# Moving the rope angle reduction and two weight splits from VectorE to GpSimd

**Profile.** One profiled execution on the slowest core, in us unless ns is written; L12 is line 12 of the kernel. 1 busy time (PEld: TensorE's weight loads), 2 busy tenths in 40 slices (PEclk: granted clock), 3 DMA queues, 4 the chain that ended last, 5 costly groups with the idle time before them and its releaser, 6 DMA issues. The chain is left out here.

```text
span 1571.6 us, 21098 instructions
## 1 busy us (share of the span) xinstructions
PE 1537.0 (98%) x8052; PEld 1295.7 (82%) x8052; DVE 835.0 (53%) x1372; ACT 672.5 (43%) x842; POOL 46.8 (3%) x40
## 2 busy tenths in 40 slices
PE   5999999999999999999999999999999999999998
PEld 4888888888888888888888878888788878788887
DVE  6646565554637364667823664256435654543523
ACT  6647465655656564635232342333223234411211
POOL 2000000000000000012000000000000000000000
PEclk9999999999999999999999999999999999999999
DMA  5121211111111111123211221122122223233601
GB/s 211 41 68 54 68 53 44 51 66 53 67 53 67 50 57 53 53 81 84 77 52 44 54 68 56 54 54 54 55 57 65 54 76 117 90 124 105 245 37 81
DMA packets 33892, 113.73 MB, mean 72 GB/s; under 512 B 5338, under 2 KB 5788, under 8 KB 33820
## 3 DMA queue, kind: packets, MB, share of 16 engines
q1 hardware_dynamic: 33828, 112.82, 22.2%
HBM read 81.77 MB, written 18.45 MB: 64 GB/s over the span
## 5 line engine op out<-in xcount | busy, mean ns | idle before, releaser
L617 PE MATMUL z_ps<-h_hi,w_hi 128*128 128x512 f32 x1392 | 559.0, 402 | 0.0
L619 PE MATMUL z_ps<-h_hi,w_lo 128*128 128x512 f32 x1392 | 550.7, 396 | 0.0
L618 PE MATMUL z_ps<-h_lo,w_hi 128*128 128x512 f32 x1392 | 550.7, 396 | 0.0
L619 PEld LDWEIGHTS z_ps<-h_hi,w_lo 128*128 128x128 f32 x1392 | 262.8, 189 | 61.8
L617 PEld LDWEIGHTS z_ps<-h_hi,w_hi 128*128 128x128 f32 x1392 | 263.3, 189 | 57.4 <-issue 0.7
L618 PEld LDWEIGHTS z_ps<-h_lo,w_hi 128*128 128x128 f32 x1392 | 263.3, 189 | 56.7
L1206 DVE TENSOR_TENSOR w_lo<-w_stage,w_hi 128x1024 fp32r<-128x1024 f32 x89 | 110.1, 1237 | 275.8 <-ACT w_hi L947 275.5
L955 ACT ACTIVATE zz<-z_ps 128x512 f32<-128x512 f32 x48 | 28.7, 599 | 213.4 <-PE z_ps L619 139.0
L955 ACT ACT_TABLE_LOAD x61 | 78.3, 1283 | 77.3 <-PE z_ps L619 76.6
L947 ACT ACTIVATE w_hi<-w_stage 128x1024 fp32r<-128x1024 f32 x89 | 93.7, 1053 | 0.4
L782 PE MATMUL pc<-pt,vb 128*128 128x128 f32 x560 | 76.9, 278 | 0.7 <-ACT pt L1113 0.7
(11 more groups left out here) (248 smaller groups left out, 2249.2 us busy)
## 6 DMA issues: line engine op xcount, KB each, us to landing
w_stage<-w_in SPq DMA_DIRECT2D x88, 512.0 KB, 3.4
z_swap<-zz SPq DMA_DIRECT2D x96, 128.0 KB, 2.3
gate_d<-gate SPq DMA_DIRECT2D x16, 512.0 KB, 3.7
x_in<-x SPq DMA_DIRECT2D x8, 512.0 KB, 7.3
o_a_d<-o_a SPq DMA_DIRECT2D x8, 512.0 KB, 4.8
w_stage<-w_a SPq DMA_DIRECT2D x8, 512.0 KB, 3.3
cos_t<-gate_d SPq DMA_DIRECT2D x8, 512.0 KB, 3.3
sin_t<-gate_d SPq DMA_DIRECT2D x8, 512.0 KB, 3.9
```

The source lines that it names most:

```text
L617: nc.tensor.matmul(z_ps[hf][:], w_hi[s][:, k, :], h_hi[:, k, t], start=k == 0, stop=False)
L618: nc.tensor.matmul(z_ps[hf][:], w_hi[s][:, k, :], h_lo[:, k, t], start=False, stop=False)
L619: last = nc.tensor.matmul(z_ps[hf][:], w_lo[s][:, k, :], h_hi[:, k, t], start=False, stop=k == KT - 1)
```

**Starting point.**

- median of 3 runs: 1571.76 us (1571.35 to 1573.34)
- the profiled execution: its own time, its span: 1573.34 us, 1571.6 us
- TensorE busy: 1537.0 us, 98% of the span
- VectorE busy: 835.0 us, 53%
- ScalarE busy: 672.5 us, 43%
- GpSimd busy: 46.8 us, 3%
- TensorE waited for x_in of VectorE, in all: 16.6 us, in 2 waits

**Reference program.**

```python
h = rmsnorm(x, norm_w)
z = h @ w_in                       # 88 column chunks of 128
# branch A, 8 heads: chunkwise recurrence S_t = diag(f_t) S_(t-1) + k_t v_t^T, o_t = S_t^T q_t
# branch B, 4 pairs of heads, 3 groups (window, dilation): q and k are rotated first:
inv_freq = ROPE_THETA ** (-jnp.arange(0, dim, 2) / dim)
ang = positions[..., None] * inv_freq
cos, sin = jnp.cos(ang), jnp.sin(ang)
# merge
merged = sigmoid(gates_a) * (o_a @ w_branch_a) + sigmoid(gates_b) * (o_b @ w_branch_b)
out = rmsnorm(x + merged @ w_out, final_norm_w)
```

**Patch.** The 16 dependent steps that reduce the rope angles leave VectorE (where they stood in slots 0 to 3 of the first pair) and become 22 steps on GpSimd: 2 ahead of the mask preparation, 20 behind it, each waiting for the one before. The fused multiply and add of VectorE becomes a multiply and an add there, with a further tile between. The tiles of the steps are others: `turns` and `less` lie on `o_sq` and `o_a`, and the positions are loaded into `vt`. GpSimd also forms `w_lo` of chunks 0 and 1, which VectorE did between the scaling of `x_in` and the `h_lo` splits. The memset of `shift` goes ahead of the masks. ScalarE runs the two Sin calls ahead of the attention slots instead of in slot 3, and waits for the rope steps in the first head (before `vt` is written) and in slot 2 of each later head (before `o_sq` is written).

```diff
--- before.py
+++ after.py
@@ -136,9 +136,6 @@
         mask_b = place("mask_b", [P, 4 * P], bf16)
         ident_b = place("ident_b", [P, P], bf16)
         sel = place("sel", [P, 2, P], f32r)
-        turns_at = top[0]
-        turns = place("turns", [P, SEQ])
-        top[0] = turns_at
         shift = place("shift", [P, SEQ], f32r)
         x_ss = place("x_ss", [P, NB])
         warm = place("warm", [P, 1])
@@ -190,7 +187,7 @@
         x_sq = lf
 
         level_in, mask_t_in, sel_in = gg, vv, vv
-        pos_in = sin_t
+        pos_in, turns, less = vt, o_sq, o_a
 
 
         top[0] = phase_base
@@ -317,9 +314,9 @@
         SUM_AFTER = [1, 3, 5, 7, 9, 11, 13, 15, 16, 17, 18, 19]
         SUM_SLOTS = {3: (0,), 4: (1,), 5: (2,), 6: (3,), 7: (4,), 8: (5,), 9: (6,), 10: (7, 8), 11: (9, 10), 12: (11,)}
         N_SUMS = len(SUM_AFTER)
-        ROPE_STEPS = 16
-        MASKS = 11
-        PADS = 7
+        ROPE_STEPS = 22
+        MASKS = 12
+        PADS = 6
         N_BR = HEADS + PAIRS
         N_UNIT_HG = 2 + len(LEVELS)
 
@@ -537,7 +534,22 @@
 
             nc.gpsimd.memset(inv128[:].bitcast(f32), 1.0 / P).then_inc(init_done, 1)
 
+            for n in range(2):
+                pool.wait_ge(w_hi_done, n + 1)
+                nc.gpsimd.tensor_tensor(w_lo[n][:], w_stage[n][:], w_hi[n][:].bitcast(f32), ALU.subtract).then_inc(w_lo_done, 1)
+            steps = [0]
+
+            def link(ins):
+
+                steps[0] += 1
+                ins.then_inc(rope_step, 1)
+                pool.wait_ge(rope_step, steps[0])
+
             pool.wait_ge(const_in, 32)
+            pool.wait_ge(col_in, 16)
+            pool.wait_ge(pos_loaded, 16)
+            link(nc.gpsimd.tensor_copy(cos_t[:], pos_in[:].bitcast(i32)))
+            link(nc.gpsimd.tensor_scalar(cos_t[:], cos_t[:], col[:, 0:1], None, ALU.mult))
             pool.wait_ge(mask_loaded, 4 * 16)
             for m in range(6):
 
@@ -546,12 +558,31 @@
             pool.wait_ge(xt_made, 2 * KT)
             nc.gpsimd.memset(scores[:], 0.0).then_inc(mask_done, 1)
             nc.gpsimd.tensor_copy(mask_b[:], mask_t_in[:, 0:4, :].rearrange("p a b -> p (a b)")).then_inc(mask_done, 1)
+            nc.gpsimd.memset(shift[:].bitcast(f32), 0.0).then_inc(mask_done, 1)
             nc.gpsimd.memset(sel[:].bitcast(f32), 0.0).then_inc(mask_done, 1)
-            pool.wait_ge(mask_done, 9)
+            pool.wait_ge(mask_done, 10)
             nc.gpsimd.tensor_copy(sel[0:2, :, :], sel_in[0:2, 4:6, :]).then_inc(mask_done, 1)
             nc.gpsimd.tensor_copy(ident_b[:], ident[:]).then_inc(mask_done, 1)
 
 
+
+            two_pi = 2 * np.pi
+            parts = [6.28125, float(np.float32(np.floor((two_pi - 6.28125) * 2 ** 20) / 2 ** 20))]
+            parts.append(float(np.float32(two_pi - parts[0] - parts[1])))
+            magic = 1.5 * 2 ** 23
+            lim = float(np.nextafter(np.float32(np.pi), np.float32(0)))
+            for s, dst in ((0, sin_t), (1, cos_t)):
+                link(nc.gpsimd.tensor_scalar(turns[:], cos_t[:], 1.0 / two_pi, 0.25 * s, ALU.mult, ALU.add))
+                link(nc.gpsimd.tensor_scalar(turns[:], turns[:], magic, magic, ALU.add, ALU.subtract))
+                for n, part_of_turn in enumerate(parts):
+                    link(nc.gpsimd.tensor_scalar(less[:], turns[:], -part_of_turn, None, ALU.mult))
+                    link(nc.gpsimd.tensor_tensor(dst[:], less[:], (dst if n else cos_t)[:], ALU.add))
+                if s:
+                    link(nc.gpsimd.tensor_scalar(dst[:], dst[:], float(np.pi / 2), None, ALU.add))
+                link(nc.gpsimd.tensor_scalar(dst[:], dst[:], lim, -lim, ALU.min, ALU.max))
+                if s == 0:
+                    link(nc.gpsimd.tensor_scalar(dst[:], dst[:], col[:, 1:2], None, ALU.mult))
+            assert steps[0] == ROPE_STEPS
 
             pool.wait_ge(pv_made, HEADS)
             pool.wait_ge(lvl_made, N_UNIT_HG * HEADS)
@@ -562,8 +593,6 @@
                 nc.gpsimd.memset(t[:].bitcast(f32), 0.0).then_inc(k_padded, 1)
             for t in k_full:
                 nc.gpsimd.memset(t[:], 0.0).then_inc(k_padded, 1)
-            pool.wait_ge(rope_step, ROPE_STEPS)
-            nc.gpsimd.memset(shift[:].bitcast(f32), 0.0).then_inc(k_padded, 1)
             pool.wait_ge(k_padded, PADS)
 
 
@@ -998,6 +1027,7 @@
             def hgrn_tail(i, slot):
 
                 if slot == 2:
+                    act.wait_ge(rope_step, ROPE_STEPS)
                     act.wait_ge(pv_made, i)
                     if not isinstance(i, int) or i > 1:
                         act.wait_ge(oa_stored, 16 * i - 16)
@@ -1023,6 +1053,8 @@
                         hgrn_tail(i, slot)
                     if cur:
                         hgrn_cur(i, slot)
+                        if first(i) and slot == 4:
+                            act.wait_ge(rope_step, 1)
                         if first(i) and slot == 6:
                             act.wait_ge(mask_done, MASKS)
                         if slot == 6 and prev:
@@ -1037,6 +1069,9 @@
             hgrn(0, False, True)
             with act.Fori(1, HEADS) as i:
                 hgrn(i, True, True)
+            nc.scalar.activation(cos_t[:], cos_t[:], ACT.Sin).then_inc(sin_done, 1)
+            nc.scalar.activation(sin_t[:], sin_t[:], ACT.Sin).then_inc(sin_done, 1)
+
             def attention(i, prev, cur):
                 for slot in range(2 * AT_CHUNKS):
                     c, hf = slot // 2, slot % 2
@@ -1094,10 +1129,6 @@
                             if prev and hf == 0:
                                 act.wait_ge(ob_stored, 16 * i)
                             take(n, hf, s_ag, ACT.Silu)
-                    if first(i) and slot == 3:
-                        act.wait_ge(rope_step, ROPE_STEPS)
-                        nc.scalar.activation(cos_t[:], cos_t[:], ACT.Sin).then_inc(sin_done, 1)
-                        nc.scalar.activation(sin_t[:], sin_t[:], ACT.Sin).then_inc(sin_done, 1)
                     if prev and slot == 13:
                         act.wait_ge(ob_taken, i * N_SUMS)
                         nc.scalar.activation(r_den[0:EDIM, :], acc[0][EDIM:P, :], ACT.Ln).then_inc(den_ln, 1)
@@ -1203,6 +1234,8 @@
             def split_lo(n, s):
 
                 dve.wait_ge(w_hi_done, n + 1)
+                if isinstance(n, int) and n == 2:
+                    dve.wait_ge(w_lo_done, 2)
                 nc.vector.tensor_tensor(w_lo[s][:], w_stage[s][:], w_hi[s][:].bitcast(f32), ALU.subtract).then_inc(w_lo_done, 1)
 
             def square(t):
@@ -1222,7 +1255,6 @@
                 dve.wait_ge(rs_done, hf + 1)
                 for t in (4 * hf, 4 * hf + 1, 4 * hf + 2):
                     nc.vector.tensor_scalar(x_in[:, t, :], x_in[:, t, :], x_rs[:, t:t + 1], None, ALU.mult).then_inc(xn_done, 1)
-                split_lo(hf, hf)
                 for u in range(KT * hf, KT * hf + KT):
                     k, ts = u % KT, slice(HALF * hf, HALF * (hf + 1))
                     dve.wait_ge(h_hi_done, u + 1)
@@ -1407,50 +1439,6 @@
                     nc.vector.tensor_tensor_reduce(out=junk[:, done % 2, 0:w], in0=max_bank(g, m)[:, h, lo:lo + w], in1=mask, scale=1.0, scalar=NEG,
                                                        op0=ALU.add, op1=ALU.max, accum_out=m_all[:, at_m:at_m + 1]).then_inc(mx_taken, 1)
 
-            two_pi = 2 * np.pi
-            parts = [6.28125, float(np.float32(np.floor((two_pi - 6.28125) * 2 ** 20) / 2 ** 20))]
-            parts.append(float(np.float32(two_pi - parts[0] - parts[1])))
-            magic = 1.5 * 2 ** 23
-            lim = float(np.nextafter(np.float32(np.pi), np.float32(0)))
-            steps = [0]
-
-            def link(ins):
-
-                steps[0] += 1
-                ins.then_inc(rope_step, 1)
-                dve.wait_ge(rope_step, steps[0])
-
-            def turn_count(s):
-
-                link(nc.vector.tensor_scalar(turns[:], cos_t[:], 1.0 / two_pi, 0.25 * s, ALU.mult, ALU.add))
-                link(nc.vector.tensor_scalar(turns[:], turns[:], magic, magic, ALU.add, ALU.subtract))
-
-            def less_turns(dst, parts_of_turn, src):
-
-                for part_of_turn in parts_of_turn:
-                    link(nc.vector.scalar_tensor_tensor(dst[:], turns[:], -part_of_turn, src[:], ALU.mult, ALU.add))
-                    src = dst
-
-            def rope_angles(slot):
-
-                if slot == 0:
-                    dve.wait_ge(pos_loaded, 16)
-                    link(nc.vector.tensor_copy(cos_t[:], pos_in[:].bitcast(i32)))
-                    link(nc.vector.tensor_scalar(cos_t[:], cos_t[:], col[:, 0:1], None, ALU.mult))
-                    turn_count(0)
-                elif slot == 1:
-                    less_turns(sin_t, parts, cos_t)
-                    link(nc.vector.tensor_scalar(sin_t[:], sin_t[:], lim, -lim, ALU.min, ALU.max))
-                    link(nc.vector.tensor_scalar(sin_t[:], sin_t[:], col[:, 1:2], None, ALU.mult))
-                elif slot == 2:
```

(10 more changed lines are left out.)

**After the run.** Run time went up by 0.85%.

The changed kernel took 1586.0 us (1583.81 to 1586.22) against 1571.55 us for the kernel before on the same chip: ratio 1.0085, 95% interval 1.0073 to 1.0097, that is 14.4 us slower. The profiled execution of the changed kernel took 1583.77 us (span 1582.0 us), that of the kernel before 1573.34 us (span 1571.6 us).

A forecast was written before the change was run, and what follows sets the result against it. TensorE was taken to bound the kernel. The terms summed as 1571.8 - 0.2 + 2.5 + 2 = 1576.1 us; the forecast was 1576.0 us, 8 times in 10 between 1571.6 and 1584.0 us.

The forecast's parts named there:

- the right side: Whole kernel: slower than before, chance 0.57, against 0.36 for within 0.2% and 0.07 for faster.
- Freeing VectorE at the start of attention gives 0: Four rope slots at the start of attention: TensorE is busy throughout, so freeing about 17 us of VectorE buys about 0 us.
- Moving the two subtractions off VectorE gains at most 0.2 us: Start: VectorE loses two w_lo subtractions (1.22 and 1.62 us) beside transposes and first h_hi copies; at most 0.2 us gained.
- Scaling x_in comes 1 to 1.5 us later in each half, together 2.5 us: Start: GpSimd's subtractions block VectorE's scaling of x_in once per half, each 1 to 1.5 us later: +2.5 us.
- The chain is 30 us long and most of what it holds up is absorbed; 2 us past the slack: First head: 20 GpSimd rope steps from about 39 us block VectorE's two-input operations; mostly absorbed, +2 us past the slack.
- Sin in ScalarE's idle time: 0: ScalarE's Sin calls, moved by the change, fall into its idle time and cost 0 us.

**Why the prediction had the right side and too small a size.**

**The main cause of the 14.4 us** is that GpSimd's arithmetic and VectorE's work hold each other up at two places where TensorE waits for VectorE: the scaling of `x_in` at the start and the first score copies of the first head. In the traces TensorE's waits there grew by 4.4 and 4.2 us, and behind its pauses it ran in part at the lower clock. With the two weight subtractions alone moved to GpSimd the kernel took 5.9 us more than before; with the rope chain alone moved, 6.8 us more; together that is 12.7 us, against 14.4 and 13.3 us in two measurements of the whole change. With the chain's arithmetic replaced by memsets of the same total length, on the same engine with the same waits, the 6.8 us were gone (ratio 0.9994, 0.9984 to 1.0003): it is the arithmetic that costs, not the waits on the chain and not a busy GpSimd. That its reading is what matters fits the lengths of VectorE's two-input operations (1.21 us beside memsets, up to 3.43 us beside arithmetic), but it was not separated from the length of a single GpSimd instruction. The sizes of the parts rest on single intervals about 2 us wide on either side.

**"Freeing VectorE at the start of attention gives 0."** Right. TensorE was busy for all of each 10 us window there before and after, while VectorE's busy time fell to 2.5 us of 10. (The steps' durations add up to 18.2 us, not the 17 us stated; the term is 0 either way.) In the run with memsets VectorE was rid of all rope steps, at a cost elsewhere that TensorE did not see, and the time did not fall beyond its interval.

**"Moving the two subtractions off VectorE gains at most 0.2 us."** Right. With the subtractions on GpSimd but held behind the scalings, the first projection matmul started 3.3 us after TensorE got `x_in`, as in the kernel before (15.66 to 18.96 us, 14.68 to 17.98 us). Where the mask casts moved away from the second scaling, that took 2.08 instead of 2.80 us, which the prediction did not count; in the whole change the subtraction and the position copy took their place.

**"Scaling x_in comes 1 to 1.5 us later in each half, together 2.5 us."** Right mechanism, too small. The three scalings took 4.16 and 4.95 us instead of 2.08 and 2.80 us: 2.1 us more in each half. The subtraction was put at about 1.9 us, twice a memset; it takes 2.36 us undisturbed and 2.83 us beside the scalings, and the scalings stood still for nearly all of the 2.36 us, not for a half or two thirds. Held behind the scalings, the same subtractions left the scalings at 2.08 us. The Trainium skill, SBUF — State Buffer, "Who interferes with whom", states that a tensor_scalar in a two-port mode and a GpSimd instruction exclude each other for the whole instruction, whichever came first. The trace agrees: 4.16 us is 2.08 us plus 2.08 us of standing still, and the subtraction beside it is itself 0.47 us longer than undisturbed.

**"The chain is 30 us long and most of what it holds up is absorbed; 2 us past the slack."** This is the step that failed most. The later 20 steps ran from 43.9 to 100.0 us, 56 us instead of 30. (By the prediction's own prices, 0.96 us for each of the 14 one-input steps and 1.9 us for each of the 6 two-input ones, the sum is 25 us, not 30.) They were priced from a memset; with VectorE idle beside them a single multiply takes 2.77 us and the subtraction of a constant after adding one 3.64 us on GpSimd, against 0.96 us for the memset. And the slack was read at the wrong place: 3.2 us of VectorE's idle time before a `w_lo`, and some 4 us between VectorE's results and TensorE's need of them. The narrow place was the first two score copies: the first was done about 1.4 us after 66.38 us, half of the pair's 2.76 us, and TensorE wanted it at 70.1 us, so 2.3 us of slack. After the change VectorE came there 11.3 us later, of which 4.7 us are the start, so 6.6 us late; less 2.3 us that is 4.3 us, and the trace has a pause of 4.16 us. Holding the same chain back until those copies were made cut the wait for them from 3.6 to 0.3 us and the loss from 5.0 to 1.9 us.

**What the prediction left out: the clock behind a pause.** It had no term for it. Behind the new pause before the scores the granted clock was 0.84 over 10 us, at its lower level of 1.2 GHz for a part of it: 1.6 us lost on top of 4.2 us. A second profile of the changed kernel, with the same waits within 0.4 us, took 2.1 us longer; its granted clock was 0.83 instead of 0.91 from 20 to 40 us and 0.85 instead of 0.92 from 80 to 100 us. At the start the kernel before loses clock as well (0.91 from 20 to 40 us in its trace, behind a pause of 1.9 us); in the four traces where that pause was only 1.2 us the granted clock stayed at 1.00 there. Executions of the changed kernel had 0.991 to 0.994 over the span, those of the kernel before 0.994 to 0.997, and within each kernel the lower clock goes with some 2 us. The two first profiles differ by 10.4 us; the one of before lay 1.8 us above its median and the one of the changed kernel 2.2 us below its own, which makes up the 14.4 us. Why the clock falls behind some pauses and not behind others of the same length is left open: the same pauses of 2.7 us near the end, for `m_all`, are followed by 0.91 from 1100 to 1120 us in the trace of before and by 1.00 from 1100 to 1140 us in that of the changed kernel.

**"Sin in ScalarE's idle time: 0."** Right: no wait of TensorE for ScalarE was added, and nothing is lost behind the first head.

By the terms: 0 - 0.2 + 2.5 + 2 us were forecast; 4.7 us at the start and 5.9 us in the first head are in the first trace of the changed kernel, 5.7 and 7.0 us in the second, the clock behind the pauses within them.

**What to carry to other kernels.**

Moving elementwise work from a half-idle VectorE to an idle GpSimd is not free: operations of VectorE with two inputs in SBUF, and its tensor_scalars and copies, may be held up beside it. Here one subtraction on GpSimd cost three scalings 2.1 us, and 11 steps of the chain cost VectorE 12.7 us in 12 of its 26 rows, a little over 1 us for each GpSimd step. So price the GpSimd steps from rows of the same form, add up what they hold up, and compare the accumulated lateness with the smallest slack before each thing TensorE waits for, not with the idle share. If work must be moved, put it where that slack is large; here the same 55 us of steps cost 5.0 us ahead of the score copies and 1.9 us behind them. A pause of TensorE can cost more than its length, as the clock may fall behind it.

**What the runs showed of the hardware.**

- GpSimd's tensor_scalar on 128x1024 float32 depends much on its pair of operations: multiply then add 1.05 us, minimum then maximum 1.04 us, a single multiply 2.77 us, add then subtract 3.64 us, with little or nothing on VectorE beside them. Subtracting or adding two tensors took 2.36 to 2.41 us, 1.9 times VectorE's 1.22 us. The Trainium skill, GPSIMD Engine Reference, "When to use GPSIMD", puts two-input operations at about twice VectorE's time, which these runs bear out, and one-input ones at roughly line rate, which holds for the memset (0.95 us) and two of the forms but not for the single multiply; there the measurement decides.
- A GpSimd memset left VectorE's two-input operations alone (1.21 us beside it) but held up its tensor_scalar (0.69 to 1.41 us) and even 256-wide copies (0.29 to 1.12 us). The Trainium skill, SBUF — State Buffer, "Who interferes with whom", says that a GpSimd instruction that only writes does not contend with two-input operations; the runs agree.
